# Reordering steps of the gates, the norm and the attention in a hybrid decoder layer on eight cores

**Profile.** The page is one execution under the profiler, slowest core; times in us unless marked ns, Lnnn a source line. Parts: engine busy times, 40 slices in busy tenths (PEclk is TensorE's granted clock), DMA queues, the critical chain, the costliest instruction groups (busy, mean ns, idle before and its releaser), DMA issues.

```text
span 363.0 us, 7259 instructions; the slowest of 8 cores (358.2 to 363.0 us)
## 1 busy us (share of the span) xinstructions
PE 316.2 (87%) x2366; PEld 161.5 (44%) x2400; DVE 239.2 (66%) x467; ACT 163.0 (45%) x350; POOL 59.0 (16%) x112
## 2 busy tenths in 40 slices
PE   0499959798799999889999999999899999989991
PEld 0364454344454444355664454455434444444440
DVE  0634494538798655799996524698986731788974
ACT  2553443059312368750703264972522324950331
POOL 3363124100102240021002031012001110001021
PEclk9999987999999999999999999999999999999998
DMA  6999999999969899994000969994001369620014
GB/s 178 274 328 306 284 318 201 133 186 187 170 152 311 132 217 200 228 281 124 2 6 6 228 118 213 266 305 116 0 3 58 88 135 296 234 66 0 2 58 173
DMA packets 27636, 59.75 MB, mean 165 GB/s; under 512 B 3280, under 2 KB 13664, under 8 KB 27584
## 3 DMA queue, kind: packets, MB, share of 16 engines
q1 hardware_dynamic: 21456, 47.73, 47.2%
q0 software_dynamic: 5280, 10.87, 18.1%
q10 hardware_dynamic: 864, 0.69, 0.8%
HBM read 57.38 MB, written 12.34 MB: 192 GB/s over the span
## 4 chain that ended last, share of the span: by engine, by line
PE 54%; DVE 19%; issue 11%; DMA 10%; ACT 2%; SPq 1%; DVEq 1%; POOL 1%; POOLq 0%; ACTq 0%
PE pb L430 26%; PE pb L515 14%; DMA stg<-w_in 7%; PE pb L440 5%; DMA yq<-xp 3%; DVE acc L1102 2%; DVE p L1063 2%; DVE hT L1023 2%; PE pb L541 2%; DVE sza L1107 2%; DVE stg L1076 1%; PE pb L460 1%; DVE cb L1090 1%; DVE acc L1098 1%; DVE yy L1135 1%
## 5 line engine op out<-in xcount | busy, mean ns | idle before, releaser
L430 PE MATMUL pb<-hT,win 128*128 128x512 bf16 (+1 forms) x787 | 180.7, 382 | 8.1 <-DVE hT L1023 2.9
L430 PEld LDWEIGHTS pb<-hT,win 128*128 128x128 bf16 x816 | 78.7, 100 | 97.5 <-issue 16.8
L515 PE MATMUL pb<-wout,u 128*128 128x512 bf16 x251 | 55.7, 379 | 1.0 <-DVE u L1141 0.9
L840 ACT ACTIVATE yq<-stg 128x1024 bf16<-128x1024 f32 x17 | 18.0, 1057 | 54.7 <-DVE stg L1164 54.7
L515 PEld LDWEIGHTS pb<-wout,u 128*128 128x128 bf16 x256 | 24.7, 98 | 30.5 <-issue 1.8
L1054 DVE TENSOR_REDUCE nmx<-pb 128x2 f32<-128x512 f32 x32 | 20.6, 685 | 17.9 <-PE pb L451 16.8
L1164 DVE TENSOR_TENSOR stg<-stg,pb 128x512 f32<-128x512 f32 x34 | 23.0, 685 | 13.1 <-PE pb L515 12.8
L809 ACT ACTIVATE p<-pb,nmx 128x256 bf16<-128x256 f32 x64 | 30.0, 510 | 3.2 <-DVE nmx L1054 3.2
L1155 DVE SCALAR_TENSOR_TENSOR stg<-stg,rs,gfin 128x1024 f32<-128x1024 f32 (+1 forms) x18 | 21.9, 1223 | 9.7 <-POOL rs L1403 9.7
L440 PE MATMUL pb<-u,w 128*32 128x512 bf16 x384 | 22.9, 380 | 0.0
L1400 POOL TENSOR_SCALAR rs<-ss 128x1 f32<-128x1 f32 x17 | 4.6, 271 | 111.8 <-ACT yq L840 111.8
(11 more groups left out here) (152 smaller groups left out, 389.6 us busy)
## 6 DMA issues: line engine op xcount, KB each, us to landing
stg<-xp SPq DMA_DIRECT2D x16, 512.0 KB, 10.2
yp<-stg SPq DMA_DIRECT2D x15, 512.0 KB, 9.5
stg<-w_in SPq DMA_DIRECT2D x13, 512.0 KB, 12.4
xpr<-xp SPq DMA_DIRECT2D x12, 512.0 KB, 11.9
u<-ud SPq DMA_DIRECT2D x36, 135.0 KB, 4.9
win<-w_in POOLq DMA_DIRECT2D x3, 1024.0 KB, 19.6
stg<-w_mem SPq DMA_DIRECT2D x4, 512.0 KB, 13.6
wout<-w_out POOLq DMA_DIRECT2D x1, 2048.0 KB, 38.0
```

Of the source, the lines that this page charges most:

```text
L430: i = pe.matmul(p[:, cols], lhsT=win[:, c, k, :], rhs=hT[b % 2][:, k, cols], start=(k == 0), stop=(k == 7))
L515: i = pe.matmul(banks[t, half][:], lhsT=o[:, k, t * 128:(t + 1) * 128], rhs=wout[:, k, half * 512:(half + 1) * 512], start=(k == 0), stop= ...
L840: act.activation(out=yq[2], in_=x_res((b, t))[0], func=AF.Square, accum_out=ss2[:, n % 4:n % 4 + 1]).then_inc(c_sq2, 1)
```

**Timings so far.**

- time, median of 3 runs: 366.24 us (364.01 to 366.27)
- profiled execution, its own time: 364.54 us
- its span on the slowest core (core 6): 363.0 us (cores: 358.2 to 363.0)
- TensorE busy: 316.2 us (87%)
- VectorE busy: 239.2 us (66%)
- ScalarE busy: 163.0 us (45%)
- GpSimd busy: 59.0 us (16%)
- chain that ended last: PE 54%, DVE 19%, issue 11%, DMA 10%, ACT 2%

**Task.**

```python
h = rmsnorm(x, g_norm)
bg_a, cg_a, v_a, z_a, a_b, g_b, z_b, q_x, z_x = split(h @ w_in)
# group A: short gated convolution, 3 taps
conv_a, new_ctx_a = causal_dwconv(ctx_a, cg_a * v_a, w_conv_a, b_conv_a)
out_a = bg_a * conv_a * silu(z_a)
# group B: 31 taps, then a LayerNorm over the channels
u_b = a_b * sigmoid(g_b)
conv_b, new_ctx_b = causal_dwconv(ctx_b, u_b, w_conv_b, b_conv_b)
out_b = silu(layernorm(conv_b, ln_g, ln_b)) * silu(z_b)
# group X: attention of 4 heads into 256 memory tokens
out_x = softmax(q @ mk.T / 8) @ mv * silu(z_x)
x = x + concat([out_a, out_b, out_x]) @ w_out
y = rmsnorm(x, g_final)
```

**Modification.** Four moves, with no work added or left out. In blocks 0 and 3 TensorE turns the third tile's scores after the first chunk of bg instead of before it. In all blocks the weighted sums come after the second chunk of za. On VectorE, for the second chunk of group A, the gate's product (`gate_a_out`) is taken ahead of the norm's steps (`ln_elem`), and the three taps and the closing product come after them. The copy of the sample group's turned scores comes one tile earlier among the output tiles.

```diff
@@ tensor_program
                 project(b, "za", 0)
                 if g0 is not None:
                     weighted_s(g0)
-                turn_p(b, 2)
+                if b in (1, 2):
+                    turn_p(b, 2)
                 project(b, "bg", 0)
+                if b in (0, 3):
+                    turn_p(b, 2)
                 ln_stats(b)
...
                 project(b, "v", 1)
+                project(b, "za", 1)
                 weighted(b)
-                project(b, "za", 1)
                 project(b, "bg", 1)
                 ln_spread(b)
@@ vector_program
+            def gate_a_out(b, j):
+
+                z = sza[j % 2]
+                on.wait_ge(c_za, by3(b, j))
+                on.wait_ge(*full("bg", b, j))
+                dve.tensor_tensor(out=z[:], in0=z[:], in1=bank_of("bg", b, j)[:], op=ALU.mult).then_inc(v_bgz, 1)
+
             def conv_a(b, j):
...
-                on.wait_ge(c_za, by3(b, j))
-                on.wait_ge(*full("bg", b, j))
-                z = sza[j % 2]
-                dve.tensor_tensor(out=z[:], in0=z[:], in1=bank_of("bg", b, j)[:], op=ALU.mult).then_inc(v_bgz, 1)
+                if j != 1:
+                    gate_a_out(b, j)
                 on.wait_ge(v_self, n)
                 on.wait_ge(v_bgz, by3(b, j))
                 on.wait_ge(*full("conv", b, 2))
-                dve.tensor_tensor(out=outT[:, j, :], in0=acc[:], in1=z[:], op=ALU.mult).then_inc(v_outa, 1)
+                dve.tensor_tensor(out=outT[:, j, :], in0=acc[:], in1=sza[j % 2][:], op=ALU.mult).then_inc(v_outa, 1)
...
                 conv_a_in(b, 1)
-                conv_a(b, 1)
+                gate_a_out(b, 1)
                 if g0 is not None:
                     score_max_s(g0 + 1)
                 ln_elem(b)
+                conv_a(b, 1)
                 if nxt:
                     copy_h(*nxt[2])
...
                     if t:
                         out_norm(b, t - 1)
-                    if g0 is not None and t == 2:
+                    if g0 is not None and t == 1:
                         turned_p_s(g0 + 1)
```

**Outcome.** Run time went up by 0.51%.

The changed kernel is slightly slower: 366.9 us median of 20 runs (364.08 to 370.63), the kernel before 364.8 us in 20 runs beside it. The ratio is 1.0051 (95% interval 1.0031 to 1.0070), about 1.9 us. The profiled execution of the changed kernel took 365.85 us, its slowest core (core 2) 364.3 us. The figure of 366.24 us ahead of the prediction was the median of three of these 20 runs of the kernel before.

A forecast was written before the change was run, and what follows sets the result against it. VectorE (attention and gates) and TensorE (output and next block's projections) were taken to set the end in turns; -1.4 (copy) - 1.5 (block 1) + 0.8 (blocks 0 and 3) + 0.2 (closing product) = -1.9 us gave 364.3 us, range 361.5 to 367.0.

The forecast's parts named there:

- In block 2 ... TensorE would only wait longer for the next tile's transposed copy: 0: Block 2: VectorE has the same work in another order, so TensorE's longer wait for the transposed copy costs 0.
- The earlier copy of the sample's scores: Sample attention's last weighted sum: its wait for the turned scores' copy, in two places, goes; 1.4 us gained.
- Block 1: Block 1: waits for the norm's additions and of the weighted sums go; 1.5 us of both together reaches the end.
- The turn behind bg: Blocks 0 and 3: a 1.50 us wait goes, but bg's chunk needs 1.89 us; 0.4 us lost in each.
- The closing product's 0.2 us: Taps' closing product on VectorE: no longer has another operation ahead of it; 0.2 us lost allowed.
- The opposite case in the prediction: VectorE swallows block 1's gain; blocks 0 and 3 lose 1.3 us each, attention's outputs coming later: 367.6 us; slower had 0.05.
- the losses elsewhere: Outside block 1 and the copy: 0.8 us lost in blocks 0 and 3, 0.2 us for the closing product.

**Why the prediction was wrong.**

The main cause of the slower time is TensorE's clock. The change takes several small waits from TensorE but leaves the work on VectorE that it waits for, so TensorE comes earlier and meets longer waits later in the block. In block 3 (core 2, and core 6 of the kernel before) it reached the output projection 32.9 us after the block's first scores instead of 34.6, while the last output of group A came from VectorE after 38.0 us instead of 37.8. The new waits are 1.5 us within block 0's output projection, 2.3 us ahead of block 2's, 1.65 us within block 3's. Behind these, in 11 of 24 pairs of core and block, the granted clock was 0.50, and 9 matmuls ran in 3.20 us instead of 16. Each time this cost about 1.7 us in blocks 0 and 3, and 1.4 to 1.8 us in block 2. With repeated matmuls put ahead of just these waits, so that TensorE was busy where it had been idle, and all else as in the change, no low clock came there and the time was 364.21 us beside 365.32 us of the kernel before, a ratio of 0.9975 instead of 1.0051.

The forecast was -1.9 us, and the measured difference +1.9 us. Point by point:

- "In block 2 ... TensorE would only wait longer for the next tile's transposed copy: 0" is the step that failed. The longer wait was foreseen (it became 2.3 us, for two of 1.15 and 0.84) and priced at nothing because VectorE sets the end there. But TensorE goes from this wait straight into its own full stretch, and 4 of 8 cores began it at half clock. The sum had no term for this, neither here nor for blocks 0 and 3, where 3 and 4 of 8 cores ran at half clock behind the new wait. That is about 2.3 us on the average core and twice 1.7 us on cores with two such blocks, the slowest one among them.
- The earlier copy of the sample's scores was to gain 1.4 us. It gained 0.8 us at each of the two transitions in every core; with this move alone the time was 364.68 us beside 365.52 us, 1.1 us less. This term was right.
- Block 1 was to gain 1.5 us, and its shortest stretch fell by 0.66 us (57.77 for 58.43). The two waits that were to go, for the norm and ahead of the weighted sums, were 0.65 and 0.54 us in block 1 of the kernel before, so 1.5 us was more than they held. TensorE did come earlier to the output projection, and waited up to 0.55 us there for VectorE, which it had not done before.
- The turn behind bg was to cost 0.4 us in blocks 0 and 3 each. VectorE waited 0.59 us for the turned scores instead of 0.53, so the cost was under 0.1 us. In part this is because the 1.89 us of bg's chunk include the tail of its last matmul, and the turn was issued behind it without that tail: from za's first matmul to the turn took 3.47 us for two chunks, 1.74 us each.
- The closing product's 0.2 us was right in size: VectorE stood 0.17 us ahead of it in block 3, and blocks 2 and 3 were 0.2 and 0.27 us longer where the clock stayed full. That all of this comes from the product is not shown.
- The opposite case in the prediction, in which blocks 0 and 3 lose 1.3 us each because attention's outputs reach VectorE later behind za, came near the time with 367.6 us, but did not cause it: without a low clock blocks 0 and 3 took 49.8 and 49.27 us for 49.8 and 49.00. A longer path on VectorE does exist in parts of the change. With VectorE's new order alone the gate's product waited 1.53 us for bg, both blocks were 1.7 to 1.9 us longer in every core, and the kernel took 369.78 us beside 365.52. The moves on TensorE are what makes that order bearable.

Without the clock the stretches sum to -1.7 us, close to the forecast, but partly by luck: block 1's gain was put too high by 0.8 us, the copy's gain too low by 0.2 us and the losses elsewhere too high by 0.4 us.

Which move brings the waits together is shown for block 2 alone: VectorE's new order, with the norm ahead of the taps, made one wait of 2.3 us of the two there also when nothing else was moved, and with VectorE's old order and the other three moves kept there were two again. The wait within the output projections of blocks 0 and 3 was 1.3 and 1.4 us with the old order, 1.5 us with the turn moved back, and 1.4 us with the new order alone, so no single move explains it. With the old order no low clock followed any of these waits and the time was 365.25 us beside 365.32. Its ratio of 0.9984 and the 0.9969 of the copy's move alone have intervals that overlap, so what the turn and the weighted sums bring beside the copy stays open.

Open: why waits of 1.32 and 1.38 us within the output projections of blocks 0 and 3 (old order on VectorE) and of 1.45 and 1.44 us (new order alone) brought no low clock in 8 cores each, while in the change 1.48 us did in 3 of 8 and 1.65 us in 4 of 8 and, with the turn moved back, 1.49 us did in 6 of 8 in block 0 and 4 of 8 in block 3. Waits of 1.50 us ahead of the turn in blocks 0 and 3 of the kernel before never did. The length of one wait does not decide it, and what does was not measured. The Trainium skill (TensorE: Matmul & The Clock Gate, Part 1) also says that the chip's watch on TensorE runs free of the kernel's start, so that runs of one kernel can differ; that would fit some cores and not others, but no run here tests it.

**What to carry to other kernels.**

When one engine waits for another that sets the pace, taking a wait away early can move it instead of ending it; ask where it gathers, and what stands behind it. A gathered wait ahead of or within a stretch in which TensorE is the bound can cost more than the waits it replaces, so look at the granted clock behind each long wait, in all cores, and not at the busy share. Time a change's moves apart and together: here the new VectorE order alone cost 4 us, and with the three other moves it cost about 2.5 us.

**What the runs showed that was not expected.**

More matmuls made the kernel faster: 26 repeated ones, run where TensorE had been idle in the three waits, took the ratio to the kernel before from 1.0051 to 0.9975.

A DMA came late in some cores. The windows for block 2's convolution are loaded behind the sample's convolution, from 212.3 us on in core 2 of the changed kernel (214.8 in the kernel before). In the kernel before no core waited for them in block 2; in the changed one cores 2, 5, 7 and 0 waited 1.7, 1.4, 0.8 and 0.5 us, the three slowest cores among them. With the copy's move alone core 6 waited 2.3 us. TensorE's earlier arrival is not the reason in core 2: counted from the first of these loads it came to them after 9.5 us in the kernel before and after 9.6 us in the changed one. The loads themselves took longer. Kernel before and changed kernel, core 2, around block 2's start (what; count, size of one, median us from issue to landing):

```profile
u<-ud SPq DMA_DIRECT2D x9, 135.0 KB, 4.8
```

```profile
u<-ud SPq DMA_DIRECT2D x9, 135.0 KB, 7.2
```

In core 1 of the changed kernel, which did not wait, it was 5.1 us. Why the loads took longer in some cores is not shown.

A wait of 3.1 us for that DMA was followed by a granted clock of 0.50 too (the change with VectorE's old order, core 2), so the low clock also follows a wait that VectorE has no part in. The stretch of the wait and the one behind it (stretch in us; its length, busy us and instructions of TensorE's matmuls, its weight loads, VectorE, ScalarE and GpSimd; then TensorE's granted clock as a share of full speed, and the DMA's share and GB/s):

```profile
222.30:225.60 3.30, 0.21 (x8) 0.11 (x8) 2.01 (x4) 3.27 (x8) 0.78 (x1) 1.00 1.09 228
225.80:229.00 3.20, 3.20 (x34) 1.22 (x28) 0.00 (x0) 1.52 (x8) 0.00 (x0) 0.50 1.09 335
```
